# Ungated feed-forward of a two-block transformer: the upper units' products with both terms of the activations in one 512-column matmul

## The edit

In pairs 2 to 13 of the ungated feed-forward the upper unit takes the joint form: per chunk one matmul of 512 columns (`w_hi` with both terms) and one of 256 (`w_lo` with `x_hi`), in the two banks `ups[2]` and `ups[3]`, the same two for all 12 units. ACT copies the half of each bank that holds `w_hi x_lo + w_lo x_hi`, with the bias, to `probs[0]`, DVE adds the other half, then makes relu and square in one instruction (`max(s, 0) * s`), and ACT copies that into `mid_hi`. Before, ACT did relu with bias from PSUM and the square, and DVE a second square. `glu_tile` calls the new `joint_tile`, with the same matmuls as before. The first two and the last two pairs stay as they were.

```diff
--- before.py
+++ after.py
@@ -122,8 +122,22 @@
 UP_INDEX = {n: q for q, n in enumerate(output_tile_units())}
 
 
+def ff_joint(j):
+
+    return 2 <= j < PAIRS1 - 2
+
+
+FF_JOINT = PAIRS1 - 4
+FF_JOINT_UNITS = [U_FF + 2 * j - 1 for j in range(PAIRS1) if ff_joint(j)]
+FF_LAST_UNITS = [U_FF + 2 * PAIRS1 - 5, U_FF + 2 * PAIRS1 - 4]
+
+
 def reads_before(n):
 
+    if n in FF_JOINT_UNITS:
+        return UP_INDEX[n]
+    if n in FF_LAST_UNITS:
+        return UP_INDEX[FF_LAST_UNITS[0]]
     return max([UP_INDEX[m] + 1 for m in UP_INDEX if m < n and glu_kind(m) == glu_kind(n)], default=0)
 
 
@@ -313,6 +327,7 @@
         glu_g = region[:, 2080:2080 + 2 * T].rearrange("p (t n) -> p t n", t=2)
         glu_m = region[:, 2592:2592 + 2 * T].rearrange("p (t n) -> p t n", t=2)
         relu_v = glu_m
+        ff_sum = glu_g
         gflat = gates[:, :, :].rearrange("p c n -> p (c n)")
         rows4 = gflat.rearrange("p (a n) -> p a n", a=4)
         row_0, row_a, row_b = rows4[:, 0:2, :], rows4[:, 0:4:3, :], rows4[:, 1:3, :]
@@ -439,6 +454,7 @@
         glu_ready = sem("glu_ready")
         conv_first = sem("conv_first")
         low_copied = sem("low_copied")
+        ff_squared = sem("ff_squared")
         conv_ready = sem("conv_ready")
         gelu_ready = sem("gelu_ready")
         mid_f32 = sem("mid_f32")
@@ -807,9 +823,24 @@
                 act.wait_ge(up_read, at.up(UP_INDEX[n] + 1))
                 a.activation(mid_hi[j % 3], relu_v, ACT.Square).then_inc(mid_hi_ready, 1)
 
+            def joint_relu_square(at, n, j):
+
+                act.wait_ge(unit_done, at.unit(n + 1))
+                low, tmp = glu_halves(0)[1], pair_view(probs[0][:, :])
+                for t in range(2):
+                    ins = a.activation(tmp[:, t, :], low[:, t, :], ACT.Identity, bias=pdyn("b_ff1", 2 * at.pair(j) + t))
+                ins.then_inc(low_copied, 1)
+                next_split(at, n)
+                act.wait_ge(ff_squared, at.pair(j - 1))
+                a.activation(mid_hi[j % 3], relu_v, ACT.Copy).then_inc(mid_hi_ready, 1)
+
             def ff_units(at, j):
-                relu_square(at, U_FF + 2 * j - 1, j)
-                next_split(at, U_FF + 2 * j - 1)
+                n = U_FF + 2 * j - 1
+                if ff_joint(j):
+                    joint_relu_square(at, n, j)
+                else:
+                    relu_square(at, n, j)
+                    next_split(at, n)
                 next_split(at, U_FF + 2 * j)
 
             relu_square(STRAIGHT, U_FF, 0)
@@ -1090,6 +1121,18 @@
                         ins = term(lo_of(n), x_hi[fill % 2], c, False, True)
                 ins.then_inc(unit_done, 1)
 
+            def joint_tile(bank, s, t, fill):
+
+                for c in range(0, DC, 2):
+                    cols = [slice(k * UC + t * P, k * UC + (t + 1) * P) for k in (c, c + 1)]
+                    for k, w in zip((c, c + 1), cols):
+                        m(bank, w_hi[s][:, w], x_both[fill % 2][:, k, :, :], start=(k == 0), stop=False,
+                          skip_group_check=True)
+                    for k, w in zip((c, c + 1), cols):
+                        ins = m(bank[:, T:2 * T], w_lo[s][:, w], x_hi[fill % 2][:, k, :], start=False,
+                                stop=(k == DC - 1), skip_group_check=True)
+                return ins
+
             def glu_tile(at, n, t, fill, kind, joint):
 
                 s = n % RING
@@ -1103,16 +1146,18 @@
                         ins = product(bank[:, 0:T], c * UC + t * P, s, x_hi[fill % 2][:, c, :], x_lo[fill % 2][:, c, :],
                                       c == 0, c == DC - 1)
                 else:
-                    for c in range(0, DC, 2):
-                        cols = [slice(k * UC + t * P, k * UC + (t + 1) * P) for k in (c, c + 1)]
-                        for k, w in zip((c, c + 1), cols):
-                            m(bank, w_hi[s][:, w], x_both[fill % 2][:, k, :, :], start=(k == 0), stop=False,
-                              skip_group_check=True)
-                        for k, w in zip((c, c + 1), cols):
-                            ins = m(bank[:, T:2 * T], w_lo[s][:, w], x_hi[fill % 2][:, k, :], start=False,
-                                    stop=(k == DC - 1), skip_group_check=True)
+                    ins = joint_tile(bank, s, t, fill)
                 if t == 1:
                     ins.then_inc(unit_done, 1)
+
+            def joint_unit(at, n, fill):
+
+                s = n % RING
+                pe.wait_ge(w_lo_ready, at.unit(n + 1))
+                pe.wait_ge(up_read, at.up(reads_before(n)))
+                for t in range(2):
+                    ins = joint_tile(glu_bank(0, t), s, t, fill)
+                ins.then_inc(unit_done, 1)
 
             def glu_unit(at, n, fill, kind, joint=True):
 
@@ -1414,6 +1459,8 @@
             def ff_units(at, j):
                 if j == 1:
                     first_unit(U_FF + 1, X_LN1, "last")
+                elif ff_joint(j):
+                    joint_unit(at, U_FF + 2 * j - 1, X_LN1)
                 else:
                     unit(at, U_FF + 2 * j - 1, X_LN1)
                 pe.wait_ge(mid_ready, at.pair(j))
@@ -1918,9 +1965,26 @@
                 v.tensor_tensor(mid_lo[s][:, :, :], relu_v, mid_hi[s][:, :, :].bitcast(F32), ALU.subtract)\
                     .then_inc(mid_ready, 1)
 
+            def joint_relu_square(at, n, j):
+
+                s = j % 3
+                dve.wait_ge(low_copied, at.pair(j - 1))
+                v.tensor_tensor(ff_sum, glu_halves(0)[0], pair_view(probs[0][:, :]), ALU.add).then_inc(up_read, 1)
+                dve.wait_ge(up_read, at.up(UP_INDEX[n] + 1))
+                v.scalar_tensor_tensor(out=relu_v, in0=ff_sum, scalar=0.0, in1=ff_sum, op0=ALU.max, op1=ALU.mult)\
+                    .then_inc(ff_squared, 1)
+                next_split(at, n)
+                dve.wait_ge(mid_hi_ready, at.pair(j + 1))
+                v.tensor_tensor(mid_lo[s][:, :, :], relu_v, mid_hi[s][:, :, :].bitcast(F32), ALU.subtract)\
+                    .then_inc(mid_ready, 1)
+
             def ff_units(at, j):
-                relu_square(at, j)
-                next_split(at, U_FF + 2 * j - 1)
+                n = U_FF + 2 * j - 1
+                if ff_joint(j):
+                    joint_relu_square(at, n, j)
+                else:
+                    relu_square(at, j)
+                    next_split(at, n)
                 next_split(at, U_FF + 2 * j)
 
             def scale_pool_weights():
@@ -1937,10 +2001,8 @@
                 ff_units(STRAIGHT, j)
             with dve.Fori(0, (PAIRS1 - 7) // 3) as i:
                 at = Looped(i, 3, 3)
-                chain.enter(i, 3)
                 for j in range(4, 7):
                     ff_units(at, j)
-            chain.leave((PAIRS1 - 7) // 3)
             ff_units(STRAIGHT, PAIRS1 - 3)
             for j in (PAIRS1 - 2, PAIRS1 - 1):
                 if j == PAIRS1 - 1:
@@ -2043,7 +2105,7 @@
                     n = units[kind]
                     upper, u = glu_halves(kind)[0], glu_u[kind][:, :, 2:T + 2]
                     if joint(j):
-                        dve.wait_ge(low_copied, 2 * at.pair(j) + kind - 1 + layer * JOINT_UNITS)
+                        dve.wait_ge(low_copied, FF_JOINT + 2 * at.pair(j) + kind - 1 + layer * JOINT_UNITS)
                         chain.link(v.tensor_tensor(u, upper, pair_view(probs[kind][:, :]), ALU.add))
                         upper = u
                     else:
```

## What the kernel has to compute

```python
h = layer_norm(DEEPNORM_ALPHA * h + attn_out, ln1_g[l], ln1_b[l])
u = jnp.square(jax.nn.relu(h @ w_ff1[l] + b_ff1[l]))
ffn_out = u @ w_ff2[l] + b_ff2[l]
h = layer_norm(DEEPNORM_ALPHA * h + ffn_out, ln2_g[l], ln2_b[l])
```

## Baseline

| what | value |
|---|---|
| time, median of 3 (lowest to highest) | 867.44 us (866.92 to 867.46) |
| the profiled execution's own time, its span | 868.07 us, 866.3 us |
| granted TensorE clock, mean | 0.996 |
| PE busy | 848.4 us (98%) |
| DVE busy | 650.4 us (75%) |
| ACT busy | 486.4 us (56%) |
| DMA | 152.51 MB, mean 176 GB/s |

### One profiled run, no edit

One profiled execution on the slowest core, in us unless ns is written; L12 is line 12 of the kernel. 1 busy time (PEld: TensorE's weight loads), 2 busy tenths in 40 slices (PEclk: granted clock), 3 DMA queues, 4 the chain that ended last, 5 costly groups with the idle time before them and its releaser, 6 DMA issues.

```text
span 866.3 us, 14394 instructions
## 1 busy us (share of the span) xinstructions
PE 848.4 (98%) x5477; PEld 751.0 (87%) x5477; DVE 650.4 (75%) x848; ACT 486.4 (56%) x711; POOL 126.3 (15%) x132
## 2 busy tenths in 40 slices
PE   8999999999999999989999999999998999999997
PEld 8998989989999999869888888979876888888895
DVE  7786667777855555787788888777766778888875
ACT  6545775445444444465665665474666666665643
POOL 3282120000500000011212001000132121200000
PEclk9999999999999999999999999999999999999999
DMA  8952234646555556543555555435224255555531
GB/s 318 334 205 103 98 133 159 228 163 244 204 208 179 181 182 237 194 146 128 188 195 194 194 194 195 166 126 194 99 97 148 98 176 188 200 197 186 186 130 49
DMA packets 24086, 152.51 MB, mean 176 GB/s; under 512 B 2443, under 2 KB 3683, under 8 KB 7523
## 3 DMA queue, kind: packets, MB, share of 16 engines
q1 hardware_dynamic: 22672, 145.44, 47.4%
q10 hardware_dynamic: 1363, 6.37, 1.9%
HBM read 150.71 MB, written 1.09 MB: 175 GB/s over the span
## 4 chain that ended last, share of the span: by engine, by line
PE 70%; DVE 5%; issue 1%; POOL 1%; ACT 1%; DVEq 0%; POOLq 0%; ACTq 0%
PE ups L1109 14%; PE down L1035 7%; PE down L1036 7%; PE down L1037 7%; PE ups L1112 7%; PE ups L1031 6%; PE ups L1030 6%; PE ups L1029 6%; PE ups L1070 2%; PE ups L1130 1%; DVE w_lo L1640 1%; PE down L1157 1%; PE down L1159 1%; PE down L1163 1%; PE down L1547 1%
## 5 line engine op out<-in xcount | busy, mean ns | idle before, releaser
L1640 DVE TENSOR_TENSOR w_lo<-w,w_hi 128x2048 fp32r<-128x2048 f32 x133 | 325.5, 2453 | 59.6 <-ACT w_hi L675 58.4
L675 ACT ACTIVATE w_hi<-w 128x2048 fp32r<-128x2048 f32 x133 | 254.1, 1912 | 87.2 <-PE down L1037 39.0
L1029 PE MATMUL ups<-x_both,w_hi 128*128 128x256 f32 x736 | 211.3, 287 | 0.0
L1030 PE MATMUL ups<-x_both,w_hi 128*128 128x256 f32 x736 | 208.1, 283 | 0.0
L1031 PE MATMUL ups<-x_both,w_lo 128*128 128x256 f32 x736 | 208.1, 283 | 0.0
L1109 PE MATMUL ups<-x_both,w_hi 128*128 128x512 f32 x512 | 160.8, 395 | 1.3 <-DVE region L2051 1.3
L1029 PEld LDWEIGHTS ups<-x_both,w_hi 128*128 128x128 f32 x736 | 141.0, 192 | 1.5 <-issue 0.7
L1030 PEld LDWEIGHTS ups<-x_both,w_hi 128*128 128x128 f32 x736 | 141.1, 192 | 0.7
L1031 PEld LDWEIGHTS ups<-x_both,w_lo 128*128 128x128 f32 x736 | 141.0, 192 | 0.0
L1112 PEld LDWEIGHTS ups<-x_both,w_lo 128*128 128x128 f32 x512 | 96.2, 188 | 22.6
L1112 PE MATMUL ups<-x_both,w_lo 128*128 128x256 f32 x512 | 100.6, 278 | 0.0
(11 more groups left out here) (228 smaller groups left out, 1098.1 us busy)
## 6 DMA issues: line engine op xcount, KB each, us to landing
w<-w_stream SPq DMA_DIRECT2D x134, 1024.0 KB, 4.8
gates<-vec_store ACTq DMA_DIRECT2D x5, 1024.0 KB, 5.3
region<-rpb SPq DMA_DIRECT2D x2, 768.0 KB, 12.8
gates<-x_in SPq DMA_DIRECT2D x2, 512.0 KB, 4.3
result<-res SPq DMA_DIRECT2D x4, 256.0 KB, 2.0
con<-consts SPq DMA_DIRECT2D x1, 801.0 KB, 7.8
proj<-bands ACTq DMA_DIRECT2D x1, 544.0 KB, 3.7
gates<-vec_store ACTq DMA_DIRECT2D x1, 512.0 KB, 3.5
```

The source lines that it names most:

```text
L675: a.activation(hi_of(n), w32[s][:, :], ACT.Copy).then_inc(w_hi_ready, 1)
L1029: m(out_ap, w_hi[slot][:, w_cols:w_cols + P], xl, start=first, stop=False, skip_group_check=True)
L1030: m(out_ap, w_hi[slot][:, w_cols:w_cols + P], xh, start=False, stop=False, skip_group_check=True)
L1640: v.tensor_tensor(lo_of(n), w32[s][:, :], hi_of(n).bitcast(F32), ALU.subtract).then_inc(w_lo_ready, 1)
```

## On the chip

The kernel needs nearly the same time, 0.33% less.

| kernel | median, us (lowest to highest) | ratio to the kernel before, 95% interval |
|---|---|---|
| before | 866.92 (866.19 to 867.67) | |
| changed | 863.65 (863.16 to 865.04) | 0.9967 (0.9958 to 0.9977) |

The change makes the kernel faster: the medians differ by 3.3 us, and the ratio comes to 2.9 us of 866.92, with an interval of 2.0 to 3.6 us. The ratio, put on the 867.44 us from which the prediction counted, gives 864.6 us, 0.6 us under the forecast and inside its range. The median of 863.65 us as it stands lies 0.15 us under that range, as the kernel before, too, came out 0.5 us lower than what was counted from.

A forecast was written before the change was run, and what follows sets the result against it. The prediction took TensorE to set the pace where the change acts, with the added ACT and DVE work fitting into idle time. Sum: 867.4 - 2.2 = 865.2 us, range 863.8 to 867.2.

The forecast's parts named there:

- only the start-up of a matmul is saved: Ungated upper units: 48 matmuls become 32 with the same streamed columns, saving matmul start-up, not work.
- the size of the saving: Ungated upper units on TensorE: 5.75 - 5.57 = 0.18 us saved per unit, times 12 is 2.2 us.
- The other side: Ungated pairs: weight splits delay the bank read-out, banks free 0.75 us late, 12 times, giving 874 us; slower had chance 0.11.

## Review

### Why the prediction was right, and where it was short

**Main cause.** The kernel became faster by about 2.9 us (interval 2.0 to 3.6; the medians differ by 3.3), and 2.48 us of it come about because the twelve changed pairs of the ungated feed-forward take 132.16 us instead of 134.64. They do so because 192 matmuls out of 864 are gone, each with its weight load. With the same banks, the same ACT and DVE work and three matmuls of 256 columns in place of one of 512 and one of 256, the pairs took 134.64 us again and the kernel 866.7 us, beside 866.6 for the kernel before.

**What a matmul costs.** The prediction said that the columns that stream stay the same and that only the start-up of a matmul is saved. The prices bear it out. Where PE never stands still, 256 columns start 0.120 us apart and 512 columns 5.47 / 24 = 0.228 us, so 256 columns cost 0.108 us and each matmul with its weight load 0.012 us besides. Sixteen of either kind make 16 x (0.120 + 0.228) = 5.57 us, and the joint unit of 16 and 16 took 5.56. From the whole stretch, 2.48 us / 192 = 0.013 us for each matmul left out. Whether the matmul's own start or its weight load costs this isn't shown, as no run leaves out one without the other. The durations in the table of costliest groups (283, 395 and 278 ns) would have promised over ten times as much: 48 x 283 - 16 x (395 + 278) = 2,816 ns per unit, 34 us in all. They overlap, and only the distance from start to start adds up.

The Trainium skill, "TensorE: Matmul & The Clock Gate", section "Back-to-back issue gap", gives the distance of isolated matmuls, which it sets apart from streams of weight loads and matmuls, as the columns over 2.4 GHz plus 2.5 ns; an estimate by it is 192 x 2.5 ns = 0.5 us for this change. This case's trace agrees on the columns (0.108 us for 256, where 256 / 2.4 GHz is 0.107) and not on the rest, 12 to 13 ns where each fp32 matmul comes with its own weight load, and the measurement decides.

**The step that was short: the size of the saving, 2.2 us predicted, 2.48 us in the pairs and 0.37 us behind them.** The prediction took one unit from the gated feed-forward, 5.57 us against 5.75, and left the lower sums as they were. The upper unit came out as read, 5.56 us. The lower sums behind it also became 0.02 us shorter (5.45 against 5.47), so a pair gained 2.48 / 12 = 0.207 us and not 0.18. The trace of the kernel before already had this figure: behind its two joint units the lower sums run from 531.58 us to the next upper unit, 5.45 us.

```profile
537.03 0.28 PE L1029 MATMUL ups<-x_both,w_hi 128*128 128x256 f32 x1
```

The step from one kind of unit to the next is part of the stretch that is to be measured. The 0.37 us behind the pairs, in the pool mixer, had no term in the prediction's sum; they are told below.

**The other side didn't come.** The fear was that the two banks, written by every joint unit, would be read out too late if a weight split got in front: 874 us. In the trace DVE's add ends 1.8 us after the unit, and PE comes back to an upper unit 5.45 us after it. In all twelve pairs ACT and DVE stood waiting for the read-out, 44.7 and 24.7 us in total, so no split was in front of it. No wait shows in the pairs either: PE is busy for 132.16 of 132.16 us, and 12 x (5.56 + 5.45) is 132.1.

**What isn't the change.** In the profiled execution of the kernel before, the granted clock was 0.56 over 3 us behind the first gated feed-forward, which cost 1.18 us there and might have passed for a part of the gain. A second trace of the same kernel shows 1.00 at that place behind the same work, and with matmuls that fill that idle gap the kernel before took 866.6 us, no less than without. So the drop came in one of two traces of the same kernel, and no part of the medians' difference is put down to it.

**Small, and its cause left open.** In the pool mixer behind the feed-forward PE waited 0.69 us for DVE instead of 1.06, 0.37 us less; in the same step DVE had waited 0.8 us for ACT instead of 1.2. It is no chance: from the end of the twelve pairs to this step the three traces with the old programs of ACT and DVE take 36.48, 36.48 and 36.49 us, and the three with the new ones 36.11, 36.11 and 36.12. One of these three is the kernel with three matmuls of 256 columns, so the shorter step goes with the changed programs of ACT and DVE and not with the matmuls; why wasn't looked for. With it the traces give 2.48 + 0.37 = 2.85 us, beside the 2.9 us of the ratio. The medians' 3.3 us needs no further cause: against the 866.59 us of the 23 further executions of the kernel before, 863.65 us is 2.9 us less. Single executions scatter by more, as the six traces reach the first of the twelve pairs anywhere from 205.63 to 206.87 us.

### What to carry to other kernels

Where TensorE never waits, read the price of a matmul from start to start, not from its duration; joining two matmuls that share their weights saved 12 to 13 ns for each one dropped here, and nothing of the columns. Look for a place in the same trace where the new form already runs and measure the whole period there, the unit that follows included. Before a difference of clock between two traces is put into a sum, take a second trace of the same kernel.

### What was not expected of the hardware

Behind one and the same stretch of part idle time (PE busy 2.34 of 4 us in one trace, 2.17 in the other) the granted clock was 0.56 over 3 us in one execution of the kernel before and 1.00 in another; the drop cost 1.18 us, 0.14% of the time. The Trainium skill, "TensorE: Matmul & The Clock Gate", section "What's actually happening", says that the number of matmuls at the low clock at the start of a kernel varies from run to run of that kernel. These two traces show such a variation in mid-kernel, with 15 matmuls in the 3 us against 25.
